# Sample tokens' value rows gathered and summed on VectorE, and gates scattered once over all keys

**Profiler page.** How to read it: one execution, slowest core, us unless ns; L and a number is a source line. 1 busy time by engine, 2 the same in 40 slices (tenths; PEclk the granted TensorE clock), 3 DMA queues, 4 the chain that set the end, 5 groups by cost and what they waited for, 6 DMA issues and landing times. The chain is left out here.

```text
span 4893.3 us, 114306 instructions
## 1 busy us (share of the span) xinstructions
PE 4684.4 (96%) x49481; PEld 3652.4 (75%) x49481; DVE 3220.1 (66%) x6336; ACT 2204.5 (45%) x3067; POOL 739.8 (15%) x354
## 2 busy tenths in 40 slices
PE   7999999999989999999996799999999899999998
PEld 4677789995537777899964477779997577778997
DVE  3695778546365967686455487777744487677844
ACT  3575343443215763434442277333343377434343
POOL 0362000004003630000010066000001156000000
PEclk8999999999989999999996699999999899999999
DMA  3444444445374444444441344444444344444443
GB/s 115 125 160 159 147 151 145 156 159 173 110 283 122 156 160 147 152 147 153 160 137 46 96 154 161 152 150 148 148 160 136 109 143 160 155 147 152 144 160 126
DMA packets 286871, 717.26 MB, mean 147 GB/s; under 512 B 25795, under 2 KB 103444, under 8 KB 285348
## 3 DMA queue, kind: packets, MB, share of 16 engines
q1 hardware_dynamic: 286374, 709.95, 43.6%
HBM read 679.19 MB, written 30.67 MB: 145 GB/s over the span
## 5 line engine op out<-in xcount | busy, mean ns | idle before, releaser
L1722 DVE SCALAR_TENSOR_TENSOR b_lo<-raw,b_hi 128x1024 f16<-128x1024 f32 x800 | 980.2, 1225 | 895.0 <-ACT b_hi L1531 889.6
L1531 ACT ACTIVATE b_hi<-raw 128x1024 f16<-128x1024 f32 x800 | 842.9, 1054 | 1028.4 <-PE ps L1644 1028.4
L1623 PE MATMUL ps<-x_hi,b_hi 128*128 128x320 f16 x4608 | 1273.2, 300 | 23.4 <-DVE x_lo L254 23.0
L1624 PE MATMUL ps<-x_lo,b_hi 128*128 128x320 f16 x4608 | 1273.7, 300 | 0.0
L1641 PE MATMUL ps<-w_hi,b_lo 128*128 128x256 f16 x4096 | 1118.2, 273 | 0.0
L1641 PE MATMUL ps<-w_lo,b_hi 128*128 128x256 f16 x4096 | 1118.0, 273 | 0.0
L1641 PE MATMUL ps<-w_hi,b_hi 128*128 128x256 f16 x4096 | 1117.7, 273 | 0.0
L1644 PE MATMUL ps<-w_lo,b_hi 128*128 128x64 f16 x4096 | 789.3, 193 | 0.0
L1644 PE MATMUL ps<-w_hi,b_lo 128*128 128x64 f16 x4096 | 789.3, 193 | 0.0
L1644 PE MATMUL ps<-w_hi,b_hi 128*128 128x64 f16 x4096 | 789.0, 193 | 0.0
L1611 POOL TENSOR_TENSOR b_lo<-raw,b_hi 128x1024 f16<-128x1024 f32 x288 | 617.1, 2143 | 829.2 <-ACT b_hi L1529 829.2
(11 more groups left out here) (282 smaller groups left out, 6925.4 us busy)
## 6 DMA issues: line engine op xcount, KB each, us to landing
raw<-in_peer_uT SPq DMA_DIRECT2D x512, 512.0 KB, 3.3
raw<-in_peer_v SPq DMA_DIRECT2D x512, 512.0 KB, 3.3
raw<-in_peer_w_q SPq DMA_DIRECT2D x64, 512.0 KB, 4.0
w_in<-in_ret_w_in SPq DMA_DIRECT2D x48, 512.0 KB, 5.0
w_in<-in_sgu_w_in SPq DMA_DIRECT2D x32, 512.0 KB, 7.6
s_in<-in_state_ret SPq DMA_DIRECT2D x32, 512.0 KB, 5.6
out<-s_new SPq DMA_DIRECT2D x32, 512.0 KB, 3.9
w_in<-in_gla_w_in SPq DMA_DIRECT2D x24, 512.0 KB, 4.7
```

The source lines that it names most:

```text
L1531: nc.scalar.activation(b_hi[:, p], raw[:, p], ACT.Copy, scale=scale_of(n)).then_inc(s.hi, 1)
L1623: nc.tensor.matmul(dst, b_hi[:, p, k, :], x_hi[:, k, :], start=(k == 0), stop=False)
L1624: nc.tensor.matmul(dst, b_hi[:, p, k, :], x_lo[:, k, :], start=False, stop=False)
L1722: nc.vector.scalar_tensor_tensor(out=b_lo[:, p].rearrange("p k e -> p (k e)"), in0=raw[:, p].rearrange("p k e -> p (k e)"), scalar=scale_o ...
```

**Old kernel.**

- runs, us: 4886.06, 4892.38, 4898.32
- median of the runs, us: 4892.38
- span of the profiled execution, us: 4893.3
- TensorE matmul busy: 4684.4 us, 96% of the span
- VectorE busy: 3220.1 us, 66%
- ScalarE busy: 2204.5 us, 45%
- GpSimd busy: 739.8 us, 15%
- DMA: 717.26 MB, mean 147 GB/s

**Reference program.**

```python
q = (xb @ w_q).reshape(t_, PEER_HEADS, PEER_QDIM)
qa, qb = jnp.split(q, 2, axis=-1)
sa, ia = lax.top_k(jnp.einsum('thd,kd->thk', qa, keys_a), PEER_TOPK)
sb, ib = lax.top_k(jnp.einsum('thd,kd->thk', qb, keys_b), PEER_TOPK)
cand = (sa[..., :, None] + sb[..., None, :]).reshape(t_, PEER_HEADS, PEER_TOPK * PEER_TOPK)
s, ci = lax.top_k(cand, PEER_TOPK)
expert = (jnp.take_along_axis(ia, ci // PEER_TOPK, axis=-1) * PEER_NKEYS
          + jnp.take_along_axis(ib, ci % PEER_TOPK, axis=-1))
gate = jax.nn.softmax(s.astype(F32), axis=-1)
u = jnp.take(u_tab, expert, axis=0)
h = jax.nn.gelu(jnp.einsum('thkd,td->thk', u, xb).astype(F32))
v = jnp.take(v_tab, expert, axis=0)
return jnp.einsum('thk,thkd->td', (gate * h).astype(xb.dtype), v)
```

**Modification.** The sample tokens leave the v blocks, the scatter and `acts`. Their activations go from the u blocks through a small stage to DRAM; GpSimd then gathers, in 64 indirect transfers a layer, one word for each pick of a partition (a sample token and half of the heads), and in 64 more the value rows of those picks, and VectorE sums the rows with gate times activation as weight. At the end of the layer eight matmuls add the two partitions of each token. For the prompt tokens the gates are scattered once, over all 128 keys, in 32 groups beside the u blocks from 56 on: blocks already there are multiplied by VectorE, for later ones ScalarE copies the gates into `acts`, and VectorE multiplies each fresh block into them. GpSimd also makes the low half of every second of the later u blocks and of every fourth v block.

```diff
-GROUPS = T // GT
-CHOOSE_AT = 72
+GROUPS = PROMPT // GT
+CHOOSE_AT = 67
...
+GATES_AT = 56
+PICKS = PH * PK * SAMPLE // 128
+CHUNK = 16
+BUFS = 6
...
+        "c_tok": (np.arange(128) % SAMPLE).astype(f)[:, None],
+        "c_pair": (V_SCALE * (np.arange(128)[:, None] % SAMPLE == np.arange(SAMPLE)[None, :])).astype(f),
...
+    h_dram = nc.dram_tensor("h_dram", [128, NK, SAMPLE], F32, kind="Internal").ap()
...
-        order = [("q", n) for n in range(2 * PH)]
-        order += [("u", c) for c in range(HALF)] + [("u", c) for c in range(HALF + REUSE, NK)]
-        for k in range(REUSE):
-            order += [("v", HALF - REUSE + k), ("u", HALF + k)]
-        order += [("v", c) for c in range(HALF - REUSE)] + [("v", c) for c in range(HALF, NK)]
+        order = [("q", n) for n in range(2 * PH)] + [("u", c) for c in range(NK)] + [("v", c) for c in range(NK)]
         total = len(order)
-        first_u, last_u = 2 * PH, order.index(("u", HALF + REUSE - 1))
-        u_order = [c for kind, c in order if kind == "u"]
-        v_order = [c for kind, c in order if kind == "v"]
-
-        def slot(c):
-            return c if c < HALF else c - REUSE
+        first_u, first_v = 2 * PH, 2 * PH + NK
...
         def by_pool(n):
 
-            return n < POOL_TO
+            if n < POOL_TO:
+                return True
+            return (n - POOL_TO) % 2 == 0 if n < first_v else (n - first_v) % 4 == 3
...
-        start_1, start_2 = first_u + HALF, last_u + 1
-        after = {}
-        for j in range(GROUPS):
-            after.setdefault(start_1 + j * 56 // GROUPS, []).append(j)
-            after.setdefault(start_2 + j * 56 // GROUPS, []).append(GROUPS + j)
-        G_BANKS = ((7, 0, 1), (7, 5, 6))
-        SCORE_BANKS = (0, 1, 2, 3, 4, 7)
-        H_BANK = 5
+        after = {first_u + GATES_AT + 2 * j: j for j in range(GROUPS)}
+        made = [GATES_AT + 2 * j + 1 for j in range(GROUPS)]
+        first_gated = made[0]
+        G_BANKS = (0, 2, 6)
+        SCORE_BANKS = (0, 1, 2, 3, 6, 7)
+        H_BANK = 4
         score_after = {4 * g + 5: g for g in range(PH // 2)}
-        slots = NK - REUSE
+        elem_at = {first_v + 5 + q: q for q in range(PICKS)}
+        add_at = {first_v + 16 + q * 27 // 16: q for q in range(PICKS)}
+        row_at = {n + 1: q + BUFS for n, q in add_at.items() if q + BUFS < PICKS}
...
-            acts = sb("acts", [128, slots, T], ctx=ctx)
+            acts = sb("acts", [128, NK, PROMPT], ctx=ctx)
...
+            fresh = sb("fresh", [128, RING, PROMPT], ctx=ctx)
+            stage = sb("stage", [128, 2, CHUNK, SAMPLE], ctx=ctx)
+            own = sb("own", [128, 2, D], ctx=ctx)
+            acc = sb("acc", [128, D], ctx=ctx)
...
+            rows = [own[:, 0, :], own[:, 1, :], x_flat[:, 0:D], x_flat[:, D:2 * D]]
+            rows += [stage[:, m].rearrange("p c t -> p (c t)") for m in range(2)]
...
-                sp.wait_ge(s.mult, 2 * GROUPS)
+                sp.wait_ge(s.mult, GROUPS)
+                sp.wait_ge(s.acc, PICKS)
                 sp.dma_start(x_T[:], x_spill).then_inc(s.spill, 16)
...
+                def gated_high(c):
+                    act.wait_ge(s.mult, GROUPS)
+                    if c >= first_gated:
+                        act.wait_ge(s.gated, c - first_gated + 1)
+                    nc.scalar.copy(w_hi[:, c % RING], acts[:, c, :]).then_inc(s.w_hi, 1)
...
+                    bank, part = H_BANK + c % 2, gated(c)
                     act.wait_ge(s.blk, n + 1)
-                    if slot(c) >= CHOOSE_AT:
+                    if c >= CHOOSE_AT:
                         act.wait_ge(s.low, 1)
-                    if c in range(HALF, HALF + REUSE):
-                        act.wait_ge(s.w_hi, c - HALF + 1)
-                        act.wait_ge(s.w_lo, c - HALF + 1)
-                    nc.scalar.activation(acts[:, slot(c), :], ps[:, H_BANK + k % 2, 0:T], ACT.Gelu_apprx_tanh,
+                    if c >= first_gated + RING:
+                        act.wait_ge(s.gated, c - RING - first_gated + 1)
+                    if part:
+                        nc.scalar.activation(fresh[:, c % RING, 0:part], ps[:, bank, 0:part], ACT.Gelu_apprx_tanh,
+                                             scale=1.0 / U_SCALE)
+                    if part < PROMPT:
+                        nc.scalar.activation(acts[:, c, part:PROMPT], ps[:, bank, part:PROMPT], ACT.Gelu_apprx_tanh,
+                                             scale=1.0 / U_SCALE)
+                    m = c // CHUNK
+                    if m >= 2:
+                        act.wait_ge(h_out[m % 2], 16 * (m // 2))
+                    nc.scalar.activation(stage[:, m % 2, c % CHUNK, :], ps[:, bank, PROMPT:T], ACT.Gelu_apprx_tanh,
                                          scale=1.0 / U_SCALE).then_inc(s.gelu, 1)
+
+                def store_h(m):
+                    act.wait_ge(s.gelu, CHUNK * (m + 1))
+                    nc.scalar.dma_start(h_dram[:, CHUNK * m:CHUNK * m + CHUNK, :], stage[:, m % 2]
+                                        ).then_inc(h_out[m % 2], 16)
+
+                def rest(j):
+
+                    act.wait_ge(s.grp, j + 1)
+                    nc.scalar.copy(acts[:, made[j]:NK, tokens(j)],
...
+                def row(q):
+                    pool.wait_ge(s.ids, 1)
+                    nc.gpsimd.indirect_dma_start(
+                        out=rows[q % BUFS], out_offset=None, in_=values,
+                        in_offset=bass.IndirectOffsetOnAxis(ap=ids_row[:, q:q + 1], axis=0)
+                    ).then_inc(row_sem[q % BUFS], 16)
+
+                def element(q):
+                    nc.gpsimd.indirect_dma_start(
+                        out=h_s[:, q:q + 1], out_offset=None, in_=h_flat,
+                        in_offset=bass.IndirectOffsetOnAxis(ap=ids_el[:, q:q + 1], axis=0)
+                    ).then_inc(el_sem[q // 8], 16)
+
                 for n in range(total):
+                    if n == first_v - 2:
+                        pool.wait_ge(s.grp, GROUPS)
+                        for q in range(4):
+                            row(q)
+                    if n == first_v + 5:
+                        pool.wait_ge(s.h_out0, 16 * (NK // CHUNK // 2))
+                        pool.wait_ge(s.h_out1, 16 * (NK // CHUNK // 2))
+                        for q in range(4, BUFS):
+                            row(q)
+                    if n in elem_at:
+                        element(elem_at[n])
+                    if n in row_at:
+                        pool.wait_ge(s.acc, row_at[n] - BUFS + 1)
+                        row(row_at[n])
...
                     for f in range(KT):
                         for m, (vv, ww) in enumerate(((b_hi, w_hi), (b_hi, w_lo), (b_lo, w_hi))):
-                            lhs, g = vv[:, p, f, :], k % RING
-                            nc.tensor.matmul(ps[:, f // 2, 256 * (f % 2):256 * (f % 2) + 256], lhs, ww[:, g, 0:PROMPT],
-                                             start=(begin and m == 0 and f % 2 == 0), stop=(end and m == 2),
-                                             skip_group_check=True)
-                            last = nc.tensor.matmul(ps[:, 4, SAMPLE * f:SAMPLE * f + SAMPLE], lhs, ww[:, g, PROMPT:T],
-                                                    start=(begin and m == 0 and f == 0), stop=(end and m == 2),
-                                                    skip_group_check=True)
+                            last = nc.tensor.matmul(ps[:, f // 2, 256 * (f % 2):256 * (f % 2) + 256], vv[:, p, f, :],
+                                                    ww[:, c % RING, :], start=(begin and m == 0 and f % 2 == 0),
+                                                    stop=(end and m == 2), skip_group_check=True)
                     last.then_inc(s.blk, 1)
...
+                def sample_rows():
+
+                    pe.wait_ge(s.acc, PICKS)
+                    for f in range(KT):
+                        nc.tensor.matmul(ps[:, 4, SAMPLE * f:SAMPLE * f + SAMPLE], acc[:, 128 * f:128 * f + 128],
+                                         pair[:], start=True, stop=True)
...
                 def scatter(j):
-                    p, h = j % 2, j // GROUPS
+                    p = j % 2
                     pe.wait_ge(s.hot, j + 1)
                     if j >= 3:
                         pe.wait_ge(s.mult, j - 2)
-                    if j == GROUPS:
-                        pe.wait_ge(s.gelu, NK)
+                        pe.wait_ge(s.rest, j - 2)
                     for e in range(GT):
-                        dst = ps[:, group_bank(j), HALF * e:HALF * e + HALF]
-                        rows = hot_b[:, p, e // 2, :, e % 2]
-                        nc.tensor.matmul(dst, rows, hot_hi[:, p, e // 2, :, e % 2], start=True, stop=False)
-                        last = nc.tensor.matmul(dst, rows, hot_lo[:, p, e // 2, :, e % 2], start=False, stop=True)
+                        dst, row = group(j)[:, e, :], hot_b[:, p, e // 2, :, e % 2]
```

(192 more changed lines are left out.)

31 lines of the change are left out of this document (9 added, 22 removed).

**Predicted.** TensorE was taken to bound the expert layers: its sum of 4892 us less 389 (348 v blocks, 41 scatter) gives 4503, plus 50 us waiting and 10 at layer ends makes 4563; predicted 4560 us, from 4475 to 4710.

**Effect.** New time over old: 0.957, so faster.

The kernel takes 4683.62 us (median of four runs; 4678.33 to 4686.38) where the one before takes 4889.22: a ratio of 0.957, with an interval of 0.9553 to 0.9588. That is 206 us faster, where 329 were forecast.

The account below looks back on a forecast made before the run.

Parts of the forecast that it names:

- Without the 64 sample columns: V blocks on TensorE: dropping the 64-column matmuls takes each block from 3.32 to 2.64 us, 348 us over 512 blocks.
- The scatter: Gate scatters on TensorE: 320 groups of 0.48 us become 128 of 0.88 us, 154 us to 113, 41 us less.
- the u blocks would stay with TensorE: U blocks: VectorE and ScalarE gain work but stay under TensorE's time; no cost was added.
- the waiting in the v blocks: V blocks: TensorE waits some 0.1 us a block, 50 us in all, with the DMA engines over nine tenths full.
- The ends of the layers: Layer ends: the sample rows add 10 us.
- nine tenths full: DMA engines in v blocks: 316 GB/s needed of about 338 when full, with 64 gathers of single words on top.
- a relief of VectorE: V blocks: VectorE makes three quarters of the low parts at 1.225 us; its total, about 2.0 of 2.64 us, fits.
- The rival, traffic: V stage, set for the experiments: gathers load the DMA engines, blocks land late, GpSimd's blocks only show it first; no chance given.
- The forecast's way to a slower kernel: V stage: GpSimd's 128 indirect transfers a layer hold it 3 us each, kernel about 4960 us; chance of slower 0.05.

**Why the time fell by 206 us and not by 329.**

The forecast was 4560 us, from 4475 to 4710; the kernel takes 4684, inside the range and faster as forecast, with two terms of the sum too small. That the range held is in part luck: its upper end left room for more waiting, but the cause of the waiting was another than the forecast had.

The main cause of the gain is that TensorE has less work: it was busy for 355 us less (4684.4 to 4329.7). Without the 64 sample columns a v block was to fall from 3.32 to 2.64 us, 348 us in all; it measured 2.62, 358 us. The scatter was to fall from 320 groups of 0.48 us to 128 of 0.88; they take 0.92, so 36 us less and not 41. Those steps held. So did the one that the u blocks would stay with TensorE: in the second layer's u stage it was busy for 512.8 of 514.0 us.

The step that failed is the waiting in the v blocks, put at 0.1 us a block and 50 us in all: it measured 153 us in the four layers, 0.3 us a block. The ends of the layers, put at 10 us, cost 29: so much longer, over the four layers, is the time from the end of the last v block to the next layer's first expert block or the kernel's end. By the profiled executions, 358 + 36 - 153 - 29 us makes 212 of the 217 us between the spans, 4893.3 and 4676.6.

It failed by its cause too. The waiting was laid to the DMA engines, nine tenths full. They came near that, at 0.78 to 0.86 of their time in seven stretches of 40 us with gathers. But with the low parts (the low float16 halves) of the v blocks all made by VectorE, and every gather kept, the changed kernel took 4540.9 us: 143 us less, the waits 25 us in place of 153, and there was a stretch of 40 us with the DMA engines at 0.92 of their time and 331 GB/s in which TensorE did not wait at all. (By this stretch the engines would reach about 360 GB/s when full, an estimate, where the forecast had 338.) So the main cause of the missing gain is that GpSimd makes the low part of every fourth v block while it also issues the gathers. Beside the row gathers and row sums, at blocks 16 to 111, the waits are 146 of the 153 us; at the other blocks, which have 8 of a layer's 32 low parts on GpSimd, they are 7.

The forecast counted this as a relief of VectorE, three quarters of 1.225 us a block. It is none: VectorE was busy for 3250.7 us in the changed kernel and for 3172.8 when it made all of them itself. While GpSimd subtracts for 2.1 us, VectorE's subtractions wait for its end: one of 0.42 us took 2.15, one of 1.22 us took 3.15. Over the v blocks, the activations' low parts grew by 512 x (692 - 417) ns = 141 us and the blocks' low parts by about 62 us more than when GpSimd works only in the u stage (748.9 - 528 x 1.224 = 103 us, against 843.0 - 656 x 1.224 = 40 us). That is over 200 us of standing still; the relief is 128 x 1.224 = 157 us. This agrees with the Trainium skill, "SBUF — State Buffer", section "SBUF: two separate sides": VectorE and GpSimd share a pair of ports under an exclusive lock that one instruction holds to its end, and a VectorE instruction with two operands in SBUF needs it against a GpSimd instruction that reads SBUF. The trace agrees on both sides: 3.15 us for 1.22 with two operands, while the `MAX8` instructions, with one, take at most 0.43 us, whether they begin during a subtraction of GpSimd or not.

How the 143 us divide is settled in part. With GpSimd subtracting data that nobody waits for, and VectorE doing only three quarters of the low parts, the kernel took 4589.9 us, so about 45 us came back. With the second pass of ScalarE that GpSimd's blocks need, and the low parts all on VectorE, it took 4570.8 us, so about 27 us came back. The rest, some 70 us if the parts add up, was not isolated. The rival, traffic, has a share, nearly all of it through GpSimd's blocks: with gathers of an eighth of the bytes the changed kernel took 4625.0 us, 59 less, and the gaps ahead of GpSimd's blocks fell from 139 to 92 us, those ahead of the others from 11 to 7. With GpSimd's low part put ahead of its gathers the kernel took 4666.8 us, and the waits moved in place of going: TensorE waited for 153 us as before.

The forecast's way to a slower kernel, indirect transfers that hold GpSimd for 3 us each, did not come: the issue of a row gather took 0.93 to 2.03 us, 1.16 in the median, that of a gather of words 2.37 at most.

The ends of the layers show one more wait. Timelines of TensorE and VectorE of the changed kernel behind the second layer's last v block:

```profile
2363.98 1.90 PE L1724 MATMUL ps<-pair,acc 128*128 128x64 f32 x16
2371.26 6.39 PE L284 MATMUL ps<-x_T,mean_w 128*128 128x320 f32 x16 [5.38 <-DVE x_T L239]
...
2369.66 1.22 DVE L235 SCALAR_TENSOR_TENSOR x_T<-x_T,ps 128x1024 f32<-128x1024 f32 x1 [9.37 <-PEq L133]
```

and the same place before the change:

```profile
2480.80 4.57 PE L279 MATMUL ps<-x_T,mean_w 128*128 128x320 f32 x16 [2.58 <-DVE x_T L234]
...
2479.19 1.22 DVE L230 SCALAR_TENSOR_TENSOR x_T<-x_T,ps 128x1024 f32<-128x1024 f32 x1 [8.12 <-PEq L129]
```

The sample rows' matmuls take 1.9 us, and VectorE begins 5.7 us behind the end of the last v block (2363.98), where it was 1.2 us (the last v block before began at 2474.7 us and takes 3.32). That is 4.5 us more, of which the sample rows' matmuls are 1.9; where the rest comes from was not tried. The matmuls that follow take 6.39 us where the same ones took 4.57: the granted clock had a mean of 0.78 in the 9 us from 2371 on, partly at 1.2 in place of 2.4 GHz, and 1.00 in the 8 us at this place before. TensorE had waited for 5.38 us ahead of them, instead of 2.58.

**What to carry to other kernels.**

Work given from VectorE to GpSimd is priced by how long it can hold VectorE too, and not only by what it takes off it: here up to 2.1 us for 1.2, and by the longer way that its blocks take. After a change that shortens the bounding engine's block, look at which block of the pattern waits (here every fourth), for its period points to the cause, and at which part of the stage (here the one with the gathers). And a DMA share of nine tenths is no proof of a limit: the fastest kernel here stood at 0.92 for 40 us in which TensorE did not wait.

**What the runs showed of the hardware.**

With the v blocks' low parts on VectorE, a stream of 512 KB loads and gathers of 4 KB rows together reached 331 GB/s at 0.92 of the DMA engines' time, more than the 316 GB/s that the forecast feared. A gather of 128 rows landed 6.2 us after its issue in the changed kernel in the median and cost GpSimd 0.93 us at least. A subtraction of two operands on VectorE, begun while GpSimd subtracts, ends behind GpSimd's: 61 of the 512 for the activations' low parts began so and took 2.14 us at least, where such an instruction takes 0.41. A 64-column matmul cost TensorE 0.03 us beside 0.11 for 256 columns, so leaving out a fifth of the columns took a fifth of the time.
